# Projection pieces inside the sample mixer, and a routing spread behind the first gathers, in a hybrid retention, attention and PEER kernel

## The chip, the cores and the metric

The kernel runs on one core of one Trainium2 chip. The metric is device time in microseconds. Five engines matter: PE (TensorE, matmuls, with its weight loads as PEld), DVE (VectorE), ACT (ScalarE), POOL (GpSimd) and SP (SyncE, which here issues DMAs). Sixteen DMA engines move data between HBM and the core. All arithmetic on tensors is fp32 except comparison tables in bf16.

## What is computed

One layer over 1024 prompt frames and 8 x 16 sample frames of running streams, D = 1024. It is cut to what the change touches:

```python
z = rmsnorm(x) @ w_in                  # 1024 x 2816: q, k, v, gate of 8 retention heads, q, k, v of attention
x = x + concat(gate * groupnorm(retention), windowed_attention) @ w_out
h = rmsnorm(x)
q = (h @ w_q).reshape(T, 8, 2, 128)    # PEER: 8 heads, 2 sides
s = einsum('tpsd,psnd->tpsn', q, keys)
s1, i1 = top_k(s[:, :, 0], 16); s2, i2 = top_k(s[:, :, 1], 16)
sc, sel = top_k(s1[..., :, None] + s2[..., None, :], 16)   # over 256 sums
eidx, gate = expert numbers of sel, softmax(sc)
act = gelu(einsum('td,tpkd->tpk', h, u_tab[eidx]))
x = x + einsum('tpk,tpkd->td', gate * act, v_tab[eidx])
y = rmsnorm(x)
```

Each token picks 8 x 16 = 128 experts, each a row of 2048 floats (u and v side by side).

## The kernel before

**Tiles and rounds.** The 1152 tokens are nine tiles of 128 tokens, one token a partition: first the sample tile (j = 0), then eight prompt tiles (j = 1 to 8). For every tile the choices 0 to 127 are worked off one by one: POOL issues an indirect DMA (`gather`, L621) that brings one expert row a token, 1 MB, into one of 7 ring buffers; DVE multiplies and sums it with h (`dot_choice`, L1557), ACT makes gelu and gate (`weigh_choice`, L1202, L1204), and either DVE adds the weighted v part to y (L1600) or ACT spreads the weight on a diagonal (L1210) and PE adds by matmul (L1046). Which of the two is a fixed table: in the first round (tile 0) DVE adds choices below 100 and the even ones below 112, PE the rest. Those 128 choices of a tile are called a round here, a choice a slot.

**The order.** Each engine runs its own program through the same numbered steps (`run`). Step `G0 + n` with `G0` = 170 is slot n, in which choice n is worked; the steps 0 to 169 ahead of it hold the sample tile's front alone. Everything else is written as threads that name the step at which each piece is due. Within an engine a thread's piece goes behind the choice of that step. The tables `AT_SAMPLE`, `AT_FIRST` (tile 1) and `AT_PROMPT` (tiles 2 to 8) hold these steps; those of tiles 1 and later count from the first slot of the tile before, since tile j's front runs during round j - 1. What an engine waits for are semaphores, so a step sets order, not time.

**A front** is the mixer (rotary products, transposes, retention, windowed attention, w_out: L976) and the router (queries with w_q: L1019, scores with the keys: L995, top 16 of each side: `top16`, then `route`). The sample mixer alone has small products for its eight streams: scores with the cached keys (L842, 32 matmuls), with the states (L884, 32) and with the cached values (L938, 16). An fp32 matmul stands as two instructions in the profile. The sample tile's routing is done in two parts (`parts(0)`): r = 0 for heads 0 to 3, needed by choice 0, and r = 1 for heads 4 to 7, needed by choice 64.

**The input projection z** is cut in 54 groups (`Z_GROUPS`) of a tile and a slice of 512 columns (one slice has 256): 0 to 5 are the sample tile, 6 to 11 tile 1, and the 42 from 12 on the tiles 2 to 8, slice by slice. A group is 8 matmuls (L795) in one of two psum banks; ACT takes it (L1087) and from group 6 on stores it to HBM, from where a front loads it (L683). The weight slices come in 14 loads into five slots (`W_SLOT`): loads 4 and 5 serve groups 6 and 7, load 6, which lies in ring buffers 2 and 3, group 8, load 7 group 9, load 8 group 10 and load 9 group 11. A load waits for the last group of the one before it in its slot.

**Ring and waits in the first round.** Six buffers are used, n mod 6. Gather 2 waits for group 8, gather 4 for the last query product of the sample tile, gather 6 and on for the add of the choice that had the buffer. Tile 1's queries use w_q in single sides; after the last z group SP loads w_q whole (8 MB, L738) for the tiles from 2 on.

## Time and profile before

| | us |
|---|---|
| median of 3 runs | 3294.16 |
| lowest and highest | 3288.2, 3297.01 |
| the profiled execution | 3301.16 |
| its span, first to last instruction | 3299.4 |
| mean granted TensorE clock | 0.958 |

The page gives busy shares of the engines over the span: PE 85%, DVE 69%, ACT 39%, POOL 45%. A share is an average over stages with different limits, and a busy PE is not PE at its peak. The windows view shows the stages; the view of one line in windows counts its instructions there, and so tells which choice an engine had reached: a dot leaves two records, the product and the read of its sum. The chain in order of time names what the end of a stretch hung on.

### The profile page before, as it was taken

To read this page: it belongs to the slowest core of one execution; us is meant where nothing else is said; L and a number is where in the kernel's file an instruction comes from. 1 tells how busy PE (TensorE), PEld (TensorE's weight loads), DVE (VectorE), ACT (ScalarE), POOL (GpSimd) and SP (SyncE) were. 2 spreads that over 40 slices of the span, in tenths; PEclk is the share of its full clock that TensorE was granted. 3 is DMA by queue.
4 is the path that set the end of the run, shared out by engine and by line. 5 is a ranking of instruction groups with operands and counts; after the bars stand their busy time and mean duration, and the time that the engine had idled before them with its cause. 6 is when DMAs were issued, how large, how long until landed. Compare 5 with 4: busy or idle time off the path is not lost.

```text
span 3299.4 us, 30018 instructions
## 1 busy us (share of the span) xinstructions
PE 2816.1 (85%) x9006; PEld 1417.0 (43%) x9006; DVE 2262.8 (69%) x5240; ACT 1296.3 (39%) x3805; POOL 1468.6 (45%) x1211
## 2 busy tenths in 40 slices
PE   8988999788978897889788978897889788977887
PEld 6745454344524452445244523452345244522222
DVE  1479778466876687678766876787668766875444
ACT  2123224353345434543454345434543454343333
POOL 5124433244644564446344644564446444643332
PEclk8898999899999999999999999999999999999999
DMA  9389999999999999999999999999999999999998
GB/s 381 122 322 400 379 401 377 370 403 412 421 418 406 415 421 415 402 414 421 416 405 413 421 418 406 415 421 415 407 412 421 418 404 417 421 418 422 422 421 354
DMA packets 189893, 1317.03 MB, mean 399 GB/s; under 512 B 22033, under 2 KB 24721, under 8 KB 38033
## 3 DMA queue, kind: packets, MB, share of 16 engines
q0 software_dynamic: 165888, 1208.03, 89.1%
q1 hardware_dynamic: 16496, 94.52, 7.2%
q10 hardware_dynamic: 7344, 12.55, 1.0%
q8 instruction: 71, 1.16, 0.1%
q14 instruction: 94, 0.76, 0.1%
HBM read 1296.27 MB, written 19.66 MB: 399 GB/s over the span
## 4 chain that ended last, share of the span: by engine, by line
DMA 42%; PE 33%; DVE 10%; ACT 9%; issue 5%; POOL 1%; ACTq 0%; SPq 0%; DVEq 0%; POOLq 0%
DMA ring_sb<-uv,expert_sb 41%; PE psum L1046 17%; PE psum L795 8%; DVE ring_sb L1557 5%; DVE y_sb L1600 3%; PE psum L1019 2%; ACT diag_sb L1210 2%; ACT weight_sb L1204 2%; ACT L1202 1%; ACT weight_sb L1202 1%; ACT front_sb L1115 1%; DMA ring_sb<-w_q 1%; PE psum L976 1%; POOL ring_sb L621 1%; PE psum L893 1%
## 5 line engine op out<-in xcount | busy, mean ns | idle before, releaser
L1046 PE MATMUL psum<-ring_sb,diag_sb 128*128 128x512 f32 x3784 | 1867.6, 627 | 422.3 <-ACT diag_sb L1210 421.4
L621 POOL DMA_INDIRECT ring_sb<-uv,expert_sb x1152 | 1414.1, 1228 | 1767.6 <-PE psum L1046 1335.1
L1557 DVE SCALAR_TENSOR_TENSOR ring_sb<-ring_sb,h_sb 128x1024 f32<-128x1024 f32 x1152 | 1408.7, 1223 | 797.9 <-DMA ring_sb<-uv,expert_sb 786.2
L1046 PEld LDWEIGHTS psum<-ring_sb,diag_sb 128*128 128x128 f32 x3784 | 681.6, 196 | 1402.2 <-ACT diag_sb L1210 818.8
L1202 ACT ACTIVATE weight_sb<-weight_sb 128x1 f32<-128x1 f32 x1152 | 232.8, 202 | 1574.8 <-DVE ring_sb L1557 1565.4
L1210 ACT ACTIVATE diag_sb<-ident_sb,weight_sb 128x128 f32<-128x128 f32 x946 | 379.7, 401 | 72.7 <-PE psum L1046 42.6
L1204 ACT ACTIVATE weight_sb<-weight_sb,gate_sb 128x1 f32<-128x1 f32 x1152 | 339.2, 294 | 37.4
L1600 DVE SCALAR_TENSOR_TENSOR y_sb<-ring_sb,weight_sb,y_sb 128x1024 f32<-128x1024 f32 x191 | 245.0, 1283 | 76.8 <-ACT weight_sb L1204 76.8
L1019 PEld LDWEIGHTS psum<-front_sb,pool_sb 128*128 128x128 f32 x1952 | 248.1, 192 | 87.8 <-issue 85.1
L795 PE MATMUL psum<-pool_sb 128*128 128x512 f32 (+1 forms) x672 | 282.6, 573 | 0.0
L1019 PE MATMUL psum<-front_sb,pool_sb 128*128 128x128 f32 x1952 | 251.2, 275 | 2.2 <-ACT front_sb L1150 2.2
L795 PEld LDWEIGHTS psum<-pool_sb 128*128 128x128 f32 x672 | 129.9, 198 | 128.1 <-issue 124.7
L976 PE MATMUL psum<-w_out_sb,front_sb 128*128 128x512 f32 x288 | 126.3, 595 | 6.2 <-ACT front_sb L1139 6.2
L1557 DVE DVE_READ_ACCUMULATOR ring_sb<-ring_sb,h_sb 128x1 f32 x1152 | 95.6, 83 | 0.0
L976 PEld LDWEIGHTS psum<-w_out_sb,front_sb 128*128 128x128 f32 x288 | 54.1, 190 | 77.5 <-issue 65.5
L1087 ACT ACTIVATE gain_final_sb<-psum,x_rstd_sb 128x512 f32<-128x512 f32 (+1 forms) x48 | 31.1, 648 | 119.6 <-PE psum L795 109.1
L1202 ACT ACT_TABLE_LOAD x48 | 61.6, 1283 | 3.9 <-ACT gain_final_sb L1087 3.2
L1419 DVE FIND_INDEX8 front_sb<-front_sb 128x8 uint32<-128x128 f32 (+1 forms) x216 | 56.9, 263 | 0.0
L1420 DVE MATCH_REPLACE8 front_sb<-front_sb 128x128 f32<-128x128 f32 (+1 forms) x216 | 54.8, 254 | 0.0
L1432 DVE FIND_INDEX8 front_sb<-front_sb 128x8 uint32<-128x128 f32 (+1 forms) x216 | 52.9, 264 | 0.0
L1244 DVE COPY held_sb<-held_sb 128x1 f32<-128x1 f32 x270 | 40.4, 150 | 16.4 <-ACT front_sb L1156 15.3
L1019 PE MATMUL psum<-front_sb,ring_sb 128*128 128x128 f32 x352 | 43.6, 279 | 6.1 <-DMA ring_sb<-w_q 6.1
(195 smaller groups left out, 1625.6 us busy)
## 6 DMA issues: line engine op xcount, KB each, us to landing
pool_sb<-w_in SPq DMA_DIRECT2D x9, 2048.0 KB, 11.0
ring_sb<-uv,expert_sb POOLq DMA_INDIRECT x1152, 12.1
ring_sb<-w_q SPq DMA_DIRECT2D x22, 512.0 KB, 9.9
front_sb<-z SPq DMA_DIRECT2D x8, 1408.0 KB, 10.4
z<-gain_final_sb ACTq DMA_DIRECT2D x40, 256.0 KB, 7.6
pool_sb<-w_q SPq DMA_DIRECT2D x4, 2048.0 KB, 21.9
pool_sb<-w_q SPq DMA_DIRECT2D x10, 512.0 KB, 8.7
x_sb<-x SPq DMA_DIRECT2D x9, 512.0 KB, 8.2
```

The costliest lines, as they stand in the source:

```text
L621: eng.indirect_dma_start(out=uv[SLOT[n]], out_offset=None, in_=dr["uv"], in_offset=bass.IndirectOffsetOnAxis(ap=expert[:, j % 2, k:k + 1], ...
L795: mm = eng.matmul(bank(g % 2)[:, 0:w], tokens[j][:, k, :], rows[:, k, :], start=(k == 0), stop=(k == KC - 1))
L976: mm = eng.matmul(bank(6 + n), catT[:, k, :], w_out[:, k, n * BANK:(n + 1) * BANK], start=(k == 0), stop=(k == KC - 1))
L1019: mm = eng.matmul(out, rows[:, k, :], hT[:, k, :], start=(k == 0), stop=(k == KC - 1))
L1046: mm = eng.matmul(bank(b + half), diag[d % DIAGS][:, :], uv[SLOT[n]][:, D + half * BANK:D + (half + 1) * BANK], start=first, stop=last)
L1202: eng.activation(weight[:, one], weight[:, one], ACT.Gelu_apprx_tanh).then_inc(gl_ready, 1)
L1204: eng.activation(weight[:, one], weight[:, one], ACT.Copy, scale=gate[:, j % 2, one]).then_inc(weight_ready, 1)
L1210: eng.activation(diag[d % DIAGS][:, :], ident[:, :], ACT.Copy, scale=weight[:, one])\
L1419: eng.max_index(where16[:, g, 0:8], best16[:, g, 0:8], values[:, g, :])
L1420: last = eng.match_replace(spare[:, g, 0:values.shape[2]], best16[:, g, 0:8], values[:, g, :], LOWEST)
L1557: eng.scalar_tensor_tensor(out=u, in0=u, scalar=1.0, in1=h[:, :], op0=ALU.mult, op1=ALU.mult, accum_out=weight[:, k:k + 1]).then_inc(dot_r ...
L1600: eng.scalar_tensor_tensor(out=(x if d < moved else y)[:, :], in0=uv[SLOT[n]][:, D:2 * D], scalar=weight[:, k:k + 1], in1=(x if d <= moved ...
```

## The change

1. Groups 6 and 7 (tile 1, slices 2 and 3) are no longer two halves at steps 143 to 146, but eight pieces of one matmul each, due at 41 to 58 and 58 to 82, between the small products of the sample mixer, which get steps of their own inside their loops. ACT takes them at steps 124 and 125. Group 8 goes to 143 and 144, right behind the sample tile's queries; groups 9 to 11 to slots 0 to 5, taken by ACT in slots 3, 5 and 7. Groups 12 and on begin in slot 6 instead of 2, with the same spacing, so the last ends in slot 119 instead of 115.
2. Routing r = 1 of the sample tile (sides 2 and 3, candidates, route) goes from steps 138 to 162 into slots 1 to 18, one piece of `top16` a slot.
3. Tile 1's front starts (load of z) in slot 20 instead of 4; its whole mixer is 16 slots later, its queries come every 2 slots from 67 instead of every 2.5 from 51, its routing ends in slot 121 instead of 115.
4. The ring order of the first round is 0, 1, 4, 5, 2, 3, and the two waits are swapped with it: gathers 2 and 3 wait for the queries, gathers 4 and 5 for group 8. `IN_X` goes from 6 to 10: so many of the first sums are kept in x before y is used, which holds tile 1's tokens until group 11. The reciprocal for the other tiles' norms is made at step 121, before the first `top16`, instead of 123.

Tables that also moved in spelling only (`wide` became a pair, `side` explicit) keep their values elsewhere.

```diff
-SLOT = [n % RING_FIRST if n < CHOSEN else ...
+SLOT = [(0, 1, 4, 5, 2, 3)[n % RING_FIRST] if n < CHOSEN else ...
 AT_FIRST = dict(
-    load=4, rope=(8, 9, 10, 11), rota=12, ...
+    load=20, rope=(24, 25, 26, 27), rota=28, ...
-    pick=(((133, 133, 133), (134, 134, 134)), ((153, 154, 155), (157, 158, 159))), gate=(135, 162))
+    pick=(((133, 133, 133), (134, 134, 134)), ((G0 + 15, G0 + 16, G0 + 16), (G0 + 17, G0 + 17, G0 + 18))),
+    gate=(135, G0 + 18), wide=(0, 1), route_wide=(0, 1))
-           + ((143, 144), (145, 146), (147, 148), (149, 150), (151, 152), (153, 154))
-           + tuple((G0 + 2 + 11 * i // 4, G0 + 3 + 11 * i // 4) for i in range(42)))
+           + ((41, 42, 43, 44, 45, 51, 57, 58), (58, 59, 60, 60, 72, 74, 76, 82))
+           + ((143, 144), (G0, G0 + 1), (G0 + 2, G0 + 3), (G0 + 4, G0 + 5))
+           + tuple((G0 + 6 + 11 * i // 4, G0 + 7 + 11 * i // 4) for i in range(42)))
+Z_TAKEN = tuple(124 + g - Z_FIRST if Z_FIRST <= g < Z_FIRST + 2 else due[-1] + (3 if due[-1] < G0 else 2)
+                for g, due in enumerate(Z_SLOTS))
-IN_X = 6
+IN_X = 10
                 if n == 2:
+                    eng.wait_ge(q_psum, SLICES)
+                if n == 4:
                     eng.wait_ge(z_psum, Z_LAST_OF_LOAD[W_SLOT.index(4)] + 1)
-                if n == 4:
-                    eng.wait_ge(q_psum, SLICES)
...
-                    for half in range(2):
-                        yield Z_SLOTS[g][half]
+                    per = KC // len(Z_SLOTS[g])
+                    for piece, due in enumerate(Z_SLOTS[g]):
+                        yield due
...
-                        for k in range(half * KC // 2, (half + 1) * KC // 2):
+                        for k in range(piece * per, (piece + 1) * per):
...
                     for q in range(PAIRS):
+                        yield at(j, "oTr", q)
...
-                    yield Z_SLOTS[g][1] + (3 if Z_SLOTS[g][1] < G0 else 2)
+                    yield Z_TAKEN[g]
...
-                    yield 123 if i else 12
+                    yield 121 if i else 12
```

The order of PE before, in the sample mixer, around the scores with the states (L884); L866 and L893 are transposes:

```order
L866 MATMUL psum<-ident_sb,ring_sb 128x128 x4
L872 MATMUL psum<-kaT_sb,front_sb 128x128 x4
L866 MATMUL psum<-ident_sb,ring_sb 128x128 x4
L872 MATMUL psum<-kaT_sb,front_sb 128x128 x4
L884 MATMUL psum<-front_sb,ring_sb 128x16 x32
L893 MATMUL psum<-ident_sb,front_sb 128x128 x16
L922 MATMUL psum<-ident_sb,ring_sb 128x128
L925 MATMUL psum<-front_sb 128x64 x2
```

The 32 small products stand in one row, with transposes and other products of 64 or 128 columns around them.

The order of PE now at the same place; L892 was L884, L873 was L866, and L801 is the projection (L795 before), in which y_sb holds tile 1's tokens:

```order
L873 MATMUL psum<-ident_sb,ring_sb 128x128 x4
L879 MATMUL psum<-kaT_sb,front_sb 128x128 x4
L801 MATMUL psum<-pool_sb,y_sb 128x512
L873 MATMUL psum<-ident_sb,ring_sb 128x128 x4
L879 MATMUL psum<-kaT_sb,front_sb 128x128 x4
L892 MATMUL psum<-front_sb,ring_sb 128x16 x8
L801 MATMUL psum<-pool_sb,y_sb 128x512
L892 MATMUL psum<-front_sb,ring_sb 128x16 x8
L801 MATMUL psum<-pool_sb,y_sb 128x512 x2
L892 MATMUL psum<-front_sb,ring_sb 128x16 x8
L801 MATMUL psum<-pool_sb,y_sb 128x512
L892 MATMUL psum<-front_sb,ring_sb 128x16 x8
```

Projection matmuls now stand one or two at a time behind every eight small products.

The order of DVE before, at the end of routing r = 1 (expert and gate) and the start of the dots (L1557) and adds (L1600):

```order
L1524 SCALAR_TENSOR_TENSOR expert_sb<-front_sb 128x64
L1527 TENSOR_TENSOR gate_sb<-front_sb,esum_sb 128x64
L1552 SCALAR_TENSOR_TENSOR h_sb<-x_sb,rstd_sb,gain_ffn_sb 128x1024
L1557 SCALAR_TENSOR_TENSOR ring_sb,weight_sb<-ring_sb,h_sb 128x1024 x2
L1600 SCALAR_TENSOR_TENSOR x_sb<-ring_sb,weight_sb,x_sb 128x1024
```

The first dot follows both routings; ACT, too, has all of the groups 6 to 11 ahead of its first weight (L1202).

The order of DVE now, at the end of routing r = 0 and the start of the dots (L1569) and adds (L1612); L1422, L1429 and L1430 are `top16`:

```order
L1536 SCALAR_TENSOR_TENSOR expert_sb<-front_sb 128x64
L1539 TENSOR_TENSOR gate_sb<-front_sb,esum_sb 128x64
L1564 SCALAR_TENSOR_TENSOR h_sb<-x_sb,rstd_sb,gain_ffn_sb 128x1024
L1569 SCALAR_TENSOR_TENSOR ring_sb,weight_sb<-ring_sb,h_sb 128x1024 x2
L1612 SCALAR_TENSOR_TENSOR x_sb<-ring_sb,weight_sb,x_sb 128x1024
L1254 COPY held_sb<-held_sb 128x1
L1422 MAX front_sb<-front_sb 128x8 x4
L1569 SCALAR_TENSOR_TENSOR ring_sb,weight_sb<-ring_sb,h_sb 128x1024
L1612 SCALAR_TENSOR_TENSOR x_sb<-ring_sb,weight_sb,x_sb 128x1024
L1254 COPY held_sb<-held_sb 128x1
L1429 MAX_INDEX front_sb<-front_sb 128x8
L1430 MATCH_REPLACE front_sb<-front_sb 128x128
```

The first dots follow routing r = 0, and a piece of r = 1 stands behind each slot's dot and add; on ACT the groups 9 to 11 come between the weights.

## Rows read from the trace of the kernel before

**Rows 1.** The page: the span, and DMA in 40 slices of it, in tenths.

```profile
span 3299.4 us, 30018 instructions
...
DMA  9389999999999999999999999999999999999998
```

**Rows 2.** Windows; the columns stand in the first row.

```profile
core 0: us, PE busy (x) PEld busy (x) DVE busy (x) ACT busy (x) POOL busy (x), PEclk, DMA share, GB/s
50.00:100.00 50.00, 48.90 (x238) 44.97 (x236) 14.50 (x15) 10.33 (x23) 43.93 (x36) 0.56 0.64 247
100.00:150.00 50.00, 46.89 (x235) 33.57 (x236) 17.29 (x42) 7.38 (x12) 0.00 (x0) 0.89 0.30 99
3150.00:3200.00 50.00, 40.00 (x82) 13.68 (x81) 24.97 (x41) 17.96 (x60) 18.93 (x21) 1.00 1.01 422
```

**Rows 3.** Windows of the dots alone (L1557): busy, records, clock, DMA.

```profile
223.00:373.00 150.00, 57.75 (x94) 0.90 0.96 391
373.00:541.00 168.00, 60.10 (x98) 0.98 1.00 406
541.00:608.00 67.00, 25.69 (x42) 0.97 0.85 307
608.00:656.00 48.00, 8.79 (x15) 0.76 1.01 421
```

**Rows 4.** Windows with the granted clock, columns as in rows 2.

```profile
56.00:110.00 54.00, 51.53 (x244) 49.35 (x244) 16.81 (x22) 11.01 (x25) 38.24 (x31) 0.50 0.58 220
256.00:284.00 28.00, 28.00 (x99) 16.17 (x98) 27.54 (x34) 8.12 (x25) 12.50 (x10) 1.00 1.01 409
289.00:295.00 6.00, 5.18 (x16) 4.15 (x17) 3.07 (x5) 5.93 (x21) 2.38 (x2) 0.50 1.00 415
```

**Rows 5.** Groups, 53 to 110 us, PE: form, count | busy, mean ns | idle.

```profile
L884 PE MATMUL psum<-front_sb,ring_sb 128*128 128x16 f32 x64 | 13.8, 374 | 0.0
L842 PE MATMUL psum<-front_sb,ring_sb 64*128 64x32 f32 x64 | 10.6, 351 | 0.0
```

**Rows 6.** The chain in order of time: start, us, what.

```profile
172.39 27.48 PE psum L795 x64
199.89 9.66 DMA pool_sb<-w_in
209.59 5.42 PE psum L795 x16
```

**Rows 7.** Timeline of SP, the loads of w_in: start, us, what.

```profile
102.78 0.34 SPq L646 DMA_DIRECT2D ring_sb<-w_in  x1
...
179.29 20.93 SPq L646 DMA_DIRECT2D pool_sb<-w_in  x3
```

**Rows 8.** Timeline of POOL: start, us, gather [idle before, releaser].

```profile
175.91 1.12 POOL L621 DMA_INDIRECT ring_sb<-uv,expert_sb  x1 [79.79 <-DVE gate_sb L1527]
...
193.26 0.93 POOL L621 DMA_INDIRECT ring_sb<-uv,expert_sb  x1 [14.99 <-PE psum L795]
...
219.42 1.68 POOL L621 DMA_INDIRECT ring_sb<-uv,expert_sb  x1 [21.43 <-DVE x_sb L1600]
```

**Rows 9.** Timeline of DVE, first dot and first add.

```profile
202.72 1.22 DVE L1557 SCALAR_TENSOR_TENSOR ring_sb<-ring_sb,h_sb 128x1024 f32<-128x1024 f32 x1
...
217.86 1.28 DVE L1600 SCALAR_TENSOR_TENSOR x_sb<-ring_sb,weight_sb,x_sb 128x1024 f32<-128x1024 f32 x1 [12.77 <-ACT weight_sb L1204]
```

**Rows 10.** The page, DMA issues: name, count, us to landing.

```profile
ring_sb<-uv,expert_sb POOLq DMA_INDIRECT x1152, 12.1
```

**Rows 11.** Groups, 373 to 608 us, PE: form, count | busy, mean ns | idle.

```profile
L795 PE MATMUL psum<-pool_sb 128*128 128x512 f32 x398 | 179.7, 601 | 0.0
L1019 PE MATMUL psum<-front_sb,ring_sb 128*128 128x128 f32 x160 | 21.1, 283 | 4.1 <-DMA ring_sb<-w_q 4.1
L1046 PE MATMUL psum<-ring_sb,diag_sb 128*128 128x512 f32 x41 | 20.2, 613 | 3.2 <-ACT diag_sb L1210 3.2
L1019 PE MATMUL psum<-front_sb,pool_sb 128*128 128x128 f32 x96 | 12.8, 276 | 1.1 <-ACT front_sb L1150 1.1
```

More of the change, by code:

```diff
@@ L151 @@
 STEPS_ALL = TILES * CHOSEN
-SLOT = [n % RING_FIRST if n < CHOSEN else (6, 2, 3, 4, 5, 0, 1)[(n - CHOSEN) % RING] for n in range(STEPS_ALL)]
+SLOT = [(0, 1, 4, 5, 2, 3)[n % RING_FIRST] if n < CHOSEN else (6, 2, 3, 4, 5, 0, 1)[(n - CHOSEN) % RING] for n in range(STEPS_ALL)]
 PRIOR, LOADS = [], []
@@ L172 @@
     S=31, gn=(33, 34, 35), gstd=35, ret=(38, 39), cat=40, catT=40, catT_copy=42, y=42, y_per=3, x_load=43, x1=50,
-    ms=51, rstd=54, h=54, hT=54, hT_copy=56, q=56, q_per=2, wide=1, cand=(97, 102), sc_per=1, width=(108,), exp_gate=(109,),
-    rank=(113,), pick=(((111, 112, 113), (115, 116, 117)),), gate=(119,))
+    ms=51, rstd=54, h=54, hT=54, hT_copy=56, q=56, q_per=2, side=(68, 76, 84, 92), cand=(97, 102), sc_per=1, width=(108,),
+    exp_gate=(109,), rank=(113,), pick=(((111, 112, 113), (115, 116, 117)),), gate=(119,), wide=(1,), route_wide=(1,))
@@ L176 @@
 AT_FIRST = dict(
-    load=4, rope=(8, 9, 10, 11), rota=12, qkT=13, qaT=13, qkT_copy=(15, 16), sc=16, sw1=17, scT=18, sw0=18, qTd=19,
-    sm=(20, 21, 22, 23), mx=24, exp=25, pT=(26, 27, 28, 29), pT_copy=(30, 31), st=30, o=31, oa=32,
-    S=33, gn=(34, 35, 36), gstd=36, ret=(37, 38), cat=39, catT=40, catT_copy=41, y=41, y_per=3, x_load=41, x1=47,
-    ms=48, rstd=50, h=50, hT=50, hT_copy=51, q=51, q_per=2.5, wide=1, cand=(100, 103), sc_per=2, width=(106,),
-    exp_gate=(107,), rank=(110,), pick=(((109, 110, 111), (112, 113, 114)),), gate=(115,))
@@ L783, in in_projection @@
                     rows = w_slots[W_SLOT[i]][:, 0:KC * w].rearrange("p (k n) -> p k n", k=KC)
-                    for half in range(2):
-                        yield Z_SLOTS[g][half]
-                        if g == 0 and half == 0:
+                    per = KC // len(Z_SLOTS[g])
+                    for piece, due in enumerate(Z_SLOTS[g]):
+                        yield due
+                        if g == 0 and piece == 0:
                             eng.wait_ge(w_first_half_loaded, 16)
-                        elif half == 0 or g == 0:
+                        elif piece == 0 or g == 0:
                             eng.wait_ge(w_slice_loaded[W_SLOT[i]], 16 * W_TIMES[i])
-                        if half == 0:
+                        if piece == 0:
                             eng.wait_ge(tokens_ready, j + 1)
@@ L839, in mixer @@
                         for g in range(KV):
+                            yield at(j, "swT", 2 * r + g)
+                            if r == 0 and g == 0:
+                                eng.wait_ge(qkT_ready, 4)
+                                eng.wait_ge(kcT_loaded, 16)
                             for b in range(STREAMS):
@@ L936, in mixer @@
                         for b in range(STREAMS):
+                            if b % 4 == 0:
+                                yield at(j, "oTa", 2 * g + b // 4)
+                                if g == 0 and b == 0:
+                                    eng.wait_ge(x_std_ready, 1)
                             own = slice(DEC * b, DEC * (b + 1))
@@ L1435, in router @@
             def router(j):
-                wide = at_table(j)["wide"]
                 yield at(j, "rstd")
@@ L1451, in best_of_side @@
                     some = slice(SLICE * g, SLICE * (g + 1))
-                    base = at(j, "q") + int(SLICE * at_table(j)["q_per"]) * (g + 1) + 4
+                    base = at(j, "side", g)
+                    wide = at_table(j)["wide"][g * len(parts(j)) // SLICES]
                     yield base
@@ L1461, in best_of_head @@
                     some = slice(SLICE * g, SLICE * (g + 1))
+                    wide = at_table(j)["wide"][g * len(parts(j)) // HEAD_SLICES]
                     yield at(j, "cand", g)
@@ L1478, in route @@
                     width_at = at(j, "width", i)
+                    wide = at_table(j)["route_wide"][i]
                     yield width_at
```

36 lines of the change are left out of this document (18 added, 18 removed).

## The prediction

> **What bounds the kernel now.** I read the busy table and the 40 slices first, then the windows, then the chain in order of time. The engines' shares name no bound (TensorE, 85% busy, is pipelined), but the DMA row does: after the fifth slice it stands at 9 in nearly every slice [rows 1]. In the steady part the 16 DMA engines are full at 422 GB/s while DVE is busy half the time [rows 2]. The gathers are 1152 times 1 MB, and the diff changes none of them. So from the second round on (one round is the 128 gathers of a token tile) the time is bytes over bandwidth, and a change can win only where DMA waits for something. That is ahead of dot 128: DMA is 0.64 busy in 50 to 100 us, 0.30 in 100 to 150 [rows 2]. The question is therefore only how much earlier the second round starts. Counting the two records that a dot has, dots 4 to 50 lie in 223 to 373 us, 51 to 99 up to 541, 100 to 120 up to 608, and 121 to 128 up to 656 [rows 3]; there were four dots before 223.
>
> **Part 1, projection pieces in the sample mixer.** From 56 to 110 us TensorE is busy for 51.5 of 54 us at a granted clock of 0.50, its 1.2 GHz level [rows 4]. It had fallen there while the engine ran nothing but small products. The largest groups are 64 instructions of 16 columns in 13.8 us and 64 of 32 columns in 10.6 us [rows 5], about 0.21 us each. The change takes the 16 matmuls of groups 6 and 7 (two instructions each, 0.43 us an instruction by 27.48 us for 64 [rows 6]) and puts one or two between every eight products. Cost at full clock: 32 x 0.43 = 13.8 us added to a stretch that is nearly all TensorE's. Gain: if the clock stays at 2.4 GHz, the 51.5 busy us become 26, so 25.5 are saved. Net 12 us earlier for all that follows. Does it hold? For: in 256 to 284 us wide pieces alternate with products of 64 rows and of 128 and 256 columns, at a clock of 1.00; against: in 289 to 295 us, pieces between transposes with waits ran at 0.50 [rows 4]. The 16-column products are the thinnest material, so I expect one or two short falls, and take 2 us off: **10 us**. The ends are 12 up and, with the low level throughout, pieces at 0.86: 27.5 us added, some 2 of them in waits, so 25 down.
>
> The trace and a rule can be weighed here. The row shows the low clock on an engine with almost no idle time [rows 4]. The Trainium skill (TensorE: Matmul & The Clock Gate, Part 1) says that sustained activity releases the throttle and idleness brings it back. By it this stretch would be fast already and the pieces could only add their length: minus 13.8, plus the 2 us of waits. The trace disagrees on the premise, since busy time did not lift the clock.
>
> What this part takes out behind the router's queries: groups 6 and 7 no longer stand between the last query product and group 8, so group 8, for which gathers wait, ends about 179 instead of 193 us. Their weight loads' successors (two slices, 4 MB, 10 us of DMA at 420) leave right behind the load at 102.8 us, into a stretch where DMA is 0.30 busy, instead of at 179 [rows 2, 7]. TensorE had stood 9.7 us for the next slice [rows 6]; that slice is still late (its buffer frees with group 9), but only a projection waits for it, no dot. ScalarE takes groups 6 and 7 between two query copies, 3 us where it idles over 5; I cost that at nothing. The ring order 0, 1, 4, 5, 2, 3 lets gathers 2 and 3 go without group 8; at the seam gather 129 waits for add 124 instead of 122, at most 2 us and under the load of w_q. IN_X only moves four sums from y to x.
>
> **Part 2, routing of heads 4 to 7 behind the first dots.** Now gather 0 leaves at 175.9, gathers 2 to 5 at 193.3, gather 6 only at 219.4 [rows 8]. DVE does the second routing from 176 to its first dot at 202.7, 25.5 us with the copy of h, and then waits 12.8 us for ScalarE [rows 9]. ScalarE stands in front of its first weight with the projections it must take, up to group 11, whose last piece ends at 215 [rows 6]. In the new order both are gone: the first dot stands right behind the first routing, and groups 9 to 11 are taken in slots 3, 5 and 7. A gather needs 12.1 us in the full stream [rows 10]; with DMA idle I take 9, so dot 0 comes at 185. Slots 0 to 19 then cost DVE 20 x (1.22 + 1.28) = 50 us [rows 9] plus the 25.5 of routing: slot 20 at 260.5, less the 10 of part 1.
>
> **Part 3, the next front from slot 20.** It began in slot 4, at 223. So it starts 37 us later on this count, before part 1. The stretch to the first query (47 slots) is spaced as before, in z groups too: 150 us [rows 3], slot 67 at 411. From there TensorE is the bound: in 373 to 608 it spends 179.7 on z pieces, 33.9 on queries and 20.2 on adds [rows 11], its whole time. Before, 24 groups (at 7.2) lay between the first query and the end of z; now, from slot 67 to 119, 19. That takes 36 off; the adds in these slots are 13 instead of about 10, plus 6. So 235 - 30 = 205, and z ends at 616 instead of 608. DVE is no bound there: 52 slots x 2.5 and some 45 of routing are 175. After z the old kernel takes 48 us for 7.5 dots [rows 3], because 8 MB of w_q go at full DMA (20 us) in between. The new one stands three slots further at that point and needs about 37: dot 128 at **653 against 656**. The routing of the next tile ends six slots later (gate 121, was 115); gather 128 leaves while DMA is full of w_q, 1.01 busy in 608 to 656 us [rows 3], so I cost this at nothing; uncovered it is 6 slots x 2.5 = 15 us.
>
> **Sum.** Parts 2 and 3 give 3 us, since the 20 and more us won at the first dots are mostly spent on routing that now lies in a stretch where DVE is full, and on a front compressed at TensorE's cost. Part 1 gives 10. With 1 or 2 us for the lighter DMA (its 4 MB are gone from 180 to 210) it is 14 or 15. The profiled execution is 3301.2 us (span 3299.4), 7 above the median of 3294.2; against the median the sum is 3280.
>
> **Rivals.**
> 1. The clock stays low in the mixer, on the slow side: 25 down, 4 up: 21 slower, 3315. It decides at whether the thin products with one piece in eight keep the high level; from about a third of the stretch at the low one the gain is gone. Chance 0.10. A variant in which the pieces run fast but the small products gain nothing costs 13.8 - 2 = 12 and gives 4 back, 3302; for it speaks no row, 0.02. It is what the skill's rule of part 1 would make of the change.
> 2. Front and z pieces collide: from slot 67 TensorE carries queries every two slots and late projections, and the routing at 121 comes too late for gather 128, which finds DMA idle. Price 10 to 15: the gain is about 0, 3290 to 3296. For it: TensorE's time is full there already [rows 11]. Chance 0.20. It turns into a loss only with rival 1.
> 3. The first round becomes DMA-bound. It was 0.96, 1.00 and 0.85 busy in its three windows [rows 3]; if the earlier start turns wholly into bytes, the saved DMA idle time is 10 (mixer) + 10 (4 MB moved) + 4 (the hole near 210, where TensorE waited too) and up to 10 of the 0.85 stretch: 34 less, 3260. Against it: the three engines' sums from slot 67 on are nearly equal, and equal sums seldom overlap fully. Chance 0.15.
> 4. The pieces are held: group 6 needs tokens that GpSimd prepares and a bank that group 4 leaves. In the code's order both are made ahead of the sixth group; 0.02, at about 3290.
>
> **How the numbers follow.** Forecast 0.50 at 3280, its own range 3268 to 3292. The range 3257 to 3304 reaches to the 34 us case on one side and to half of the low-clock loss on the other. About 0.3% (10 us) is what a measurement can tell from no change. Faster than that is rival 3 and most of the forecast, with 0.43 of its 0.50: 0.58. Within it lie rival 2, rival 4 and the rest of the forecast: 0.28. Slower: rival 1 and a tail of rival 2: 0.14.
>
> **What would show it.** Granted clock near 1.00 between 56 and 100 us,; gather 0 about 166; DVE without the 12.8 us wait; dot 20 near 250; z ending near 606; dot 128 near 641 to 645, and from there on every tile as long as before. A clock of 0.50 in the mixer makes part 1 wrong. DMA idle just ahead of dot 128 would make part 3 wrong, and a first round at 1.00 DMA share would make the forecast too small.

## The result: slower by a quarter of a per cent

| | before | after |
|---|---|---|
| median, us | 3295.24 (14 runs, 3288.2 to 3308.71) | 3303.88 (14 runs, 3300.1 to 3311.74) |
| ratio after / before | | 1.0025, 95% interval 1.0014 to 1.0037 |
| the profiled execution | 3301.16 | 3306.26 |
| its span | 3299.4 | 3304.4 |
| mean granted TensorE clock | 0.958 | 0.96 |

The forecast was 3280, some 14 us less than before; it came out 8.6 us more. That is just under the 0.3% that the prediction counted as a difference, and the interval leaves out 1, so the sign is sure. The time of 3304 lies on the upper edge of the range.

Lines moved: L801 is the projection (was L795), L849, L892 and L948 are the small products (L842, L884, L938), L1029 the queries, L1056 the adds on PE, L1569 the dot, L1612 the add on DVE, L1097 ScalarE's taking of a projection group, L626 the gather.

Windows of the kernel after, columns as in [rows 2]; the first row answers to the first of [rows 4], the next two to those of 50 to 150 us in [rows 2], the last to the steady part.

```profile
56.00:110.00 54.00, 52.90 (x249) 38.88 (x248) 13.11 (x15) 8.94 (x22) 37.58 (x31) 0.72 0.46 175
50.00:100.00 50.00, 50.00 (x214) 35.09 (x212) 9.15 (x9) 8.40 (x21) 43.26 (x35) 0.69 0.62 239
100.00:150.00 50.00, 46.45 (x246) 31.36 (x246) 19.04 (x31) 8.72 (x13) 0.00 (x0) 1.00 0.40 156
3150.00:3200.00 50.00, 39.99 (x82) 13.62 (x82) 24.99 (x41) 17.97 (x60) 19.01 (x21) 1.00 1.01 422
```

The clock is better than before (0.72 against 0.50) and far from the 1.00 forecast. The steady part is as it was: what changed lies ahead of the second round, as the prediction had it.

The start of the dots, POOL's and DVE's timeline of the kernel after (compare [rows 8] and [rows 9]):

```profile
183.15 1.90 POOL L626 DMA_INDIRECT ring_sb<-uv,expert_sb  x1 [87.69 <-DVE gate_sb L1539]
...
190.33 1.25 POOL L626 DMA_INDIRECT ring_sb<-uv,expert_sb  x1 [0.30 <-issue]
196.51 0.94 POOL L626 DMA_INDIRECT ring_sb<-uv,expert_sb  x1 [4.92 <-DVE x_sb L1612]
```

```profile
189.55 1.23 DVE L1569 SCALAR_TENSOR_TENSOR ring_sb<-ring_sb,h_sb 128x1024 f32<-128x1024 f32 x1 [5.49 <-DMA ring_sb<-uv,expert_sb]
```

Part 2 does what it says. Gather 0 leaves 7.2 us later than before, since the whole sample front is later, yet dot 0 comes 13.2 us earlier. Six gathers leave in a row, with none held by group 8 (before, gather 2 stood 14.99 us for it), gather 6 goes at 196.5 instead of 219.4, and the wait of 12.8 us for ScalarE is gone.

The times at which the work got to a point, in us from the start of each profiled execution:

| | before | after | difference |
|---|---|---|---|
| last query product of the sample tile | 170.6 | 177.8 | +7.2 |
| dot 0 | 202.7 | 189.6 | -13.1 |
| dot 20 | 269.0 | 263.2 | -5.8 |
| dot 68 | 437.3 | 422.5 | -14.8 |
| dot 100 | 541.1 | 538.5 | -2.6 |
| dot 120 | 606.7 | 605.6 | -1.1 |
| last projection group, and load of w_q whole | 608.0 | 624.5 | +16.5 |
| dot 128 | 655.8 | 654.0 | -1.8 |
| dot 140 | 685.6 | 691.1 | +5.5 |
| last dot | 3289.4 | 3294.4 | +5.0 |

From dot 140 to the last dot both need 2603 to 2604 us (the kernels of the experiments 2601 to 2610). A lead of 6 to 15 us is there until dot 68 and is spent between slots 68 and 128, where the last projection group is 16.5 us late. Dot 128 is not yet behind, but the load of w_q is issued only 29.4 us ahead of it instead of 47.8, and the 12 dots from 128 to 140 take 37.1 us instead of 29.8. Waits of PE in 200 to 310 us, then in 460 to 625 us, kernel after: line, releaser, us in total, times, longest.

```profile
PE psum L801 <- ACT gain_final_sb L1097: 17.3, 5, 6.2
PE psum L824 <- DVE front_sb L1311: 9.2, 1, 9.2
PE psum L830 <- DVE front_sb L1322: 1.6, 1, 1.6
...
PE psum L1029 <- DMA pool_sb<-w_q: 5.5, 1, 5.5
PE psum L1056 <- ACT diag_sb L1220: 1.1, 1, 1.1
```

The same view of the kernel before has no wait of L795 for ScalarE. Now TensorE stands 17.3 us there in front of projection groups whose psum bank ScalarE has not yet emptied. ScalarE empties it in a given slot, hence behind a given dot; the front that used to lie between the groups comes 16 slots later. From 460 us on it is the other way round. Pieces of the chain in order of time, kernel after:

```profile
515.51 3.44 PE psum L801 x8
518.95 0.89 PE psum L1029 x8
519.84 0.89 PE psum L1005 x8
520.73 3.44 PE psum L801 x8
524.17 1.78 PE psum L1029 x16
525.95 3.44 PE psum L801 x8
...
588.83 1.59 ACT front_sb L1172
...
621.04 3.43 PE psum L801 x8
624.48 1.73 PE psum L1056 x4
626.46 0.94 POOL ring_sb L626
```

From 515 us to the last group the chain leaves TensorE only once, for 7.9 us from 588.8, when it runs through ScalarE: this stretch is set by TensorE. That the 17 us idle early are what is missing late is a theory at this point, not yet shown.

### The profile page after: what moved, and what is told of

It is laid out like the page before. It is cut to its first block, busy times and chain, and to the rows that moved or that the text cites. A ratio compares the mean times of both kernels' runs of the same rounds, so it can differ in the third digit from the quotient of the medians.

```text
span 3304.4 us, 30018 instructions
## 1 busy us (share of the span) xinstructions
PE 2814.9 (85%) x9006; PEld 1410.2 (43%) x9006; DVE 2260.2 (68%) x5240; ACT 1295.1 (39%) x3805; POOL 1438.5 (44%) x1211
## 4 chain that ended last, share of the span: by engine, by line
DMA 42%; PE 27%; DVE 10%; ACT 9%; issue 5%; POOL 1%; ACTq 0%; DVEq 0%; SPq 0%; POOLq 0%
DMA ring_sb<-uv,expert_sb 41%; PE psum L1056 17%; DVE ring_sb L1569 5%; PE psum L801 4%; DVE y_sb L1612 3%; ACT diag_sb L1220 2%; ACT weight_sb L1214 2%; PE psum L1029 1%; ACT L1212 1%; ACT weight_sb L1212 1%; ACT front_sb L1125 1%; POOL ring_sb L626 1%; DMA pool_sb<-w_q 0%; PE psum L901 0%; ACT front_sb L1172 0%
## 5 line engine op out<-in xcount | busy, mean ns | idle before, releaser
L1056 PE MATMUL psum<-ring_sb,diag_sb 128*128 128x512 f32 x3784 | 1867.3, 627 | 413.5 <-ACT diag_sb L1220 412.4
L626 POOL DMA_INDIRECT ring_sb<-uv,expert_sb x1152 | 1384.1, 1201 | 1803.3 <-PE psum L1056 1366.8
L1569 DVE SCALAR_TENSOR_TENSOR ring_sb<-ring_sb,h_sb 128x1024 f32<-128x1024 f32 x1152 | 1407.7, 1222 | 816.1 <-DMA ring_sb<-uv,expert_sb 806.0
L1056 PEld LDWEIGHTS psum<-ring_sb,diag_sb 128*128 128x128 f32 x3784 | 682.9, 196 | 1389.7 <-ACT diag_sb L1220 798.1
L801 PE MATMUL psum<-pool_sb 128*128 128x512 f32 (+1 forms) x672 | 286.2, 577 | 14.3 <-ACT gain_final_sb L1097 14.3
L1029 PEld LDWEIGHTS psum<-front_sb,pool_sb 128*128 128x128 f32 x1952 | 250.5, 193 | 93.1 <-issue 85.5
L1612 DVE SCALAR_TENSOR_TENSOR y_sb<-ring_sb,weight_sb,y_sb 128x1024 f32<-128x1024 f32 x187 | 239.5, 1281 | 72.0 <-ACT weight_sb L1214 71.9
L1029 PE MATMUL psum<-front_sb,pool_sb 128*128 128x128 f32 x1952 | 253.5, 277 | 6.6 <-DMA pool_sb<-w_q 5.5
L801 PEld LDWEIGHTS psum<-pool_sb 128*128 128x128 f32 x672 | 130.8, 200 | 143.5 <-issue 139.7
L1569 DVE DVE_READ_ACCUMULATOR ring_sb<-ring_sb,h_sb 128x1 f32 x1152 | 94.1, 82 | 0.0
L1097 ACT ACTIVATE gain_final_sb<-psum,x_rstd_sb 128x512 f32<-128x512 f32 (+1 forms) x48 | 30.9, 645 | 82.5 <-PE psum L801 81.9
L1429 DVE FIND_INDEX8 front_sb<-front_sb 128x8 uint32<-128x128 f32 (+1 forms) x216 | 56.6, 262 | 0.0
L1430 DVE MATCH_REPLACE8 front_sb<-front_sb 128x128 f32<-128x128 f32 (+1 forms) x216 | 54.6, 253 | 0.0
L1029 PEld LDWEIGHTS psum<-front_sb,ring_sb 128*128 128x128 f32 x352 | 43.0, 195 | 9.9 <-issue 6.7
## 6 DMA issues: line engine op xcount, KB each, us to landing
pool_sb<-w_in SPq DMA_DIRECT2D x9, 2048.0 KB, 11.8
```

Of the source, the lines that this page charges most:

```text
L626: eng.indirect_dma_start(out=uv[SLOT[n]], out_offset=None, in_=dr["uv"], in_offset=bass.IndirectOffsetOnAxis(ap=expert[:, j % 2, k:k + 1], ...
L801: mm = eng.matmul(bank(g % 2)[:, 0:w], tokens[j][:, k, :], rows[:, k, :], start=(k == 0), stop=(k == KC - 1))
L1029: mm = eng.matmul(out, rows[:, k, :], hT[:, k, :], start=(k == 0), stop=(k == KC - 1))
L1056: mm = eng.matmul(bank(b + half), diag[d % DIAGS][:, :], uv[SLOT[n]][:, D + half * BANK:D + (half + 1) * BANK], start=first, stop=last)
L1429: eng.max_index(where16[:, g, 0:8], best16[:, g, 0:8], values[:, g, :])
L1430: last = eng.match_replace(spare[:, g, 0:values.shape[2]], best16[:, g, 0:8], values[:, g, :], LOWEST)
```

## Experiments

The theory after these profiles has two halves: (a) the pieces did not keep the clock up in the mixer, so the sample front got longer; (b) the later front leaves TensorE idle early in round one and that comes back at its end. The rivals are that (c) the routing inside the slots costs more than it saves, and (d) the seam at gather 128 does (order of buffers, load of w_q). Ratios are to the kernel before, run beside.

### Groups 6 and 7 back behind the queries

```diff
-           + ((41, 42, 43, 44, 45, 51, 57, 58), (58, 59, 60, 60, 72, 74, 76, 82))
-           + ((143, 144), (G0, G0 + 1), (G0 + 2, G0 + 3), (G0 + 4, G0 + 5))
+           + ((143, 144), (145, 146))
+           + ((147, 148), (G0, G0 + 1), (G0 + 2, G0 + 3), (G0 + 4, G0 + 5))
```

> The changed kernel with part 1 undone: groups 6 and 7 are again two halves each between the last query and group 8 (steps 143 to 148); routing of heads 4 to 7 in slots 1 to 18, the front from slot 20, ring order and z slots as changed. Theory A, the pieces make the sample mixer 7 us longer and that passes through whole: gather 0 back from 183.2 to about 176, total about 3297 (6 to 7 under the changed kernel's 3304), although group 8 and so gathers 4 and 5 come 14 us later than they would. Theory B, the first round is set by its own later part (TensorE from slot 67, w_q load at the seam) and swallows any start: gather 0 at 176 but total 3302 to 3305.

3305.83 us, ratio 1.0037 (1.0024 to 1.0049). That is theory B's side, just above its range; theory A is out. Parts 2 and 3 without the pieces are 12 us slower than the kernel before, where the prediction had them at 3 us of gain.

### The pieces alone

The kernel before with the pieces, group 8 at 143 and 144, groups 9 to 11 at 149 to 154 as before.

```diff
-           + ((143, 144), (145, 146), (147, 148), (149, 150), (151, 152), (153, 154))
+           + ((41, 42, 43, 44, 45, 51, 57, 58), (58, 59, 60, 60, 72, 74, 76, 82))
+           + ((143, 144), (149, 150), (151, 152), (153, 154))
```

> The kernel before with part 1 alone: groups 6 and 7 in pieces in the sample mixer, group 8 right behind the queries, everything else in its old steps. Theory A with the start of the weights as the link: the queries end 7 us later (179.5), but TensorE has 14 us less to do until group 11, so ScalarE's first weight comes at about 208 instead of 217, and the whole kernel is some 8 us faster than before: 3287. Theory B, what counts is the length of the mixer (gather 0 at 183 instead of 176): 7 us slower than before, 3302. Theory C, the first round swallows it: within 2 us of before.

3287.37 us, ratio 0.9979 (0.9968 to 0.9989): 7 us faster than before, as theory A had it. So this part alone helps, though its mixer is longer (below), and the loss is in parts 2 and 3.

### Pieces in pairs

The changed kernel; two matmuls stand together behind every eight products instead of one or two.

```diff
-           + ((41, 42, 43, 44, 45, 51, 57, 58), (58, 59, 60, 60, 72, 74, 76, 82))
+           + ((41, 41, 42, 42, 43, 43, 44, 44), (57, 57, 58, 58, 59, 59, 60, 60))
```

> The changed kernel with the sixteen pieces in pairs, two behind every eight products of the scores with the cached keys and with the states, none elsewhere. Tests whether thin material in between sets the clock: if two wide products behind eight small ones hold the high level, the stretch 57 to 98 us stays at 1.00, gather 0 comes at about 174 and the total is 8 to 9 under the changed kernel, 3295. If the clock falls in between all the same, gather 0 stays at 181 to 185 and the total at 3301 to 3306.

3297.64 us, ratio 1.0012 (1.0001 to 1.0023), between the two cases: 6 us less than the changed kernel by the medians, 4 by the ratios, by the place of 16 matmuls alone. The intervals of the two ratios overlap, so the gain is likely and not certain. The window of 56 to 110 us, columns as in [rows 2], with pairs, then in the kernel with the groups back behind the queries:

```profile
56.00:110.00 54.00, 51.53 (x301) 37.67 (x300) 22.41 (x32) 12.02 (x26) 38.23 (x31) 0.97 0.69 267
```

```profile
56.00:110.00 54.00, 51.53 (x267) 44.56 (x267) 22.59 (x32) 12.02 (x26) 39.01 (x31) 0.68 0.57 214
```

At 0.97 the 51.5 busy us hold 301 matmul records; after the change 52.9 us at 0.72 hold 249. Timeline of PE, kernel after, where single pieces stand between the small products:

```profile
55.40 1.97 PE L849 MATMUL psum<-front_sb,ring_sb 64*128 64x32 f32 x16
57.30 1.94 PE L801 MATMUL psum<-pool_sb,y_sb 128*128 128x512 f32 x2
59.17 3.62 PE L849 MATMUL psum<-front_sb,ring_sb 64*128 64x32 f32 x16
...
79.28 1.11 PE L801 MATMUL psum<-pool_sb,y_sb 128*128 128x512 f32 x2
80.23 2.38 PE L892 MATMUL psum<-front_sb,ring_sb 128*128 128x16 f32 x16
82.45 3.76 PE L801 MATMUL psum<-pool_sb,y_sb 128*128 128x512 f32 x4
86.00 3.43 PE L892 MATMUL psum<-front_sb,ring_sb 128*128 128x16 f32 x16
```

and with pairs:

```profile
79.34 1.96 PE L801 MATMUL psum<-pool_sb,y_sb 128*128 128x512 f32 x4
81.14 1.85 PE L892 MATMUL psum<-front_sb,ring_sb 128*128 128x16 f32 x16
82.85 1.96 PE L801 MATMUL psum<-pool_sb,y_sb 128*128 128x512 f32 x4
84.65 1.85 PE L892 MATMUL psum<-front_sb,ring_sb 128*128 128x16 f32 x16
```

Eight small products take 1.85 us at the high level and 3.43 at the low one, two pieces 1.96 and 3.76. After the change the clock falls in each of the two runs of small products (it is 0.52 in 57 to 71 us and 0.51 in 81 to 98), and the pieces themselves then run at half speed.

One execution does not settle how well either holds. The kernel of the ring order below has the changed kernel's mixer, the one with groups spaced closer at first has that with pairs; their windows:

```profile
56.00:110.00 54.00, 52.45 (x283) 38.38 (x283) 14.78 (x23) 11.21 (x26) 38.27 (x31) 0.84 0.57 214
```

```profile
56.00:110.00 54.00, 51.53 (x292) 38.81 (x291) 20.03 (x28) 11.01 (x25) 38.23 (x31) 0.87 0.66 253
```

The granted clock is 0.50, 0.50, 0.53, 0.68 and 0.68 in the five kernels without pieces, 0.72, 0.72, 0.72 and 0.84 in the four with single ones, and 0.87, 0.91, 0.97, 0.97 and 0.97 in the five with pairs.

### Pairs alone, and pairs with projection groups spaced closer at first

The kernel before with the pairs; then the same with this:

```diff
-           + tuple((G0 + 2 + 11 * i // 4, G0 + 3 + 11 * i // 4) for i in range(42)))
+           + tuple((G0 + n, G0 + n + 1) for n in [2 + 5 * i // 2 if i < 20 else 52 + 3 * (i - 20) for i in range(42)]))
```

> The kernel before with the sixteen pieces in pairs, nothing else. Pieces alone gave 3287.4 against 3294.1, pairs took 6 off the changed kernel. If both add, as they do when pairs shorten the mixer by holding the clock and the pieces shorten what TensorE has to do in the first round: 3281. If only the first-round work counts: 3287.

> pairs_only with the z groups from slot 2 on spaced by 2.5 slots up to slot 50, where TensorE has idle time, and by 3 behind it, where it has none; the last still ends in slot 116. If TensorE's time between first query and last z group paces the first round: 2 groups less there, up to 10 us, so 3272 to 3278. If the early slots cannot take them (DMA and DVE are full there): 3280 to 3285.

3286.13 us, ratio 0.9987 (0.9975 to 0.9999), and 3286.92 us, ratio 0.9984 (0.9971 to 0.9997). The first is the second case of its expectation, the second misses both of its cases. Both beat the kernel before, barely clear of noise; neither can be told from the single pieces alone. On this kernel the pairs' clock gives no measured gain over the singles, which stays unexplained.

### The projection groups closer, and the ring order at the seam

Two edits of the changed kernel, one each.

```diff
-           + tuple((G0 + 6 + 11 * i // 4, G0 + 7 + 11 * i // 4) for i in range(42)))
+           + tuple((G0 + 6 + 13 * i // 5, G0 + 7 + 13 * i // 5) for i in range(42)))
```

```diff
-SLOT = [... else (6, 2, 3, 4, 5, 0, 1)[(n - CHOSEN) % RING] for n in range(STEPS_ALL)]
+SLOT = [... else (6, 4, 5, 2, 3, 0, 1)[(n - CHOSEN) % RING] for n in range(STEPS_ALL)]
```

> The changed kernel with the 42 groups from slot 6 spaced by 2.6 instead of 2.75 slots, so that the last ends in slot 113 instead of 119. If the late end of z and with it the late load of w_q (624.6 us instead of 608) costs the 5 to 7 us that the changed kernel loses between dot 100 and dot 140, it regains most of them: total about 3298, w_q issued near 610. If TensorE's full time from slot 67 is the bound, groups taken earlier only hold up the queries and the dots: total 3303 to 3308.

> The changed kernel with the ring order from choice 128 on at 6, 4, 5, 2, 3, 0, 1, so that gather 129 waits for add 122 and no longer for add 124. My count of the prediction: at most 2 us, 3302 to 3304. If the seam's order holds the next round's gathers and with them DMA: 3298 to 3300.

3309.19 us, ratio 1.0046 (1.0029 to 1.0062), just above its second case, and 3303.87 us, ratio 1.0031 (1.0017 to 1.0044), its first. With closer groups the last one ends at 606 us instead of 624.5, but dot 120 comes at 621 instead of 605.6. That the groups then stand in front of adds and queries on TensorE is likely, and wasn't tested. The ring order changes nothing that can be measured; (d) falls as far as the buffers go.

### Part 3 alone

The kernel before with tile 1's front from slot 20 and the groups from slot 6 (the tables of the change, no pieces, both routings ahead of slot 0).

> The kernel before with part 3 alone: tile 1's front 16 slots later with its new spacing (queries every 2 slots from 67, gate 121), z groups from slot 6, w_q load after them; routing of heads 4 to 7 ahead of the first dot, no pieces, ring order as before. The runs so far put parts 2 and 3 together at +12 us (no_pieces 3305.8 against 3294.1). If the later front is the cost and the spread routing earns some 10 us back at the start of the dots, this kernel is the slowest of all: 3312 to 3318. If the spread routing is the cost (DVE's pieces between dots), the front's place is worth nothing: 3293 to 3297.

3304.31 us, ratio 1.004 (1.0026 to 1.0053), which is neither of the two cases. That is a loss of the size of the whole change's, without part 2 and without the pieces. Rival (c) is not needed.

### Part 3 split in two

The front from slot 20 with the groups from slot 2; and the groups from slot 6 with the front from slot 4.

> The kernel before with tile 1's front from slot 20 alone: the projection groups from 12 on begin in slot 2 as before, and nothing is in pieces or spread. It splits the 10 us that the later front and the later groups cost together (3304.3 against 3294.1). Theory A (the front's lateness costs: its queries and routing are pushed against the end of the round, beside the last projections): 3302 to 3306, with the last group's end near 605 and the gathers behind dot 120 late all the same. Theory B (the groups cost: TensorE has nothing to do in slots 0 to 6 and never gets that time back, so the last group and the load of w_q come later): 3294 to 3297, since the groups stand where they stood.

> The kernel before with the projection groups from 12 on begun in slot 6 instead of 2 alone, all of tile 1's front where it was. Theory B: 3301 to 3305, most of the 10 us. Theory A: 3294 to 3298; four slots are some 10 us of later groups, of which the lighter end of the round gives most back. A third: each costs some 5 us, 3299 both.

3313.88 us, ratio 1.0061 (1.0041 to 1.008), and 3299.42 us, ratio 1.0017 (1.0006 to 1.0028). The late front alone costs 20 us (14 to 26 by the interval), twice theory A's price; the later groups cost 5.5 alone, the third case, and with them the late front costs 10 and not 20. The first of these kernels invites a comparison, since its profiled sample front ends where that of before does (170.2 against 170.6 us). Windows from the last query product of the sample tile to the end of the last group, columns as in [rows 2]: the kernel before, then this one.

```profile
170.60:608.00 437.40, 402.94 (x1279) 218.14 (x1280) 359.06 (x788) 143.49 (x364) 158.50 (x122) 0.95 0.94 374
```

```profile
170.20:623.40 453.20, 402.56 (x1279) 218.22 (x1280) 356.02 (x783) 143.44 (x364) 158.26 (x122) 0.94 0.92 361
```

The same 1279 matmul records, the same 403 us of work, the same clock within 0.01: the stretch is 15.8 us longer, and all of it is idle time of TensorE (34.5 and 50.6 us, length less busy). Its waits in 200 to 310 us:

```profile
PE psum L800 <- ACT gain_final_sb L1096: 17.2, 2, 14.1
PE psum L823 <- DVE front_sb L1310: 7.8, 1, 7.8
```

The 14.1 us are not a gap that a missing front left. Timelines of SP, DVE and PE at the place, late front with groups from slot 2:

```profile
262.72 0.33 SPq L650 DMA_DIRECT2D pool_sb<-w_in  x1
263.16 0.38 SPq L687 DMA_DIRECT2D front_sb<-z  x1
```

```profile
274.80 1.23 DVE L1568 SCALAR_TENSOR_TENSOR ring_sb<-ring_sb,h_sb 128x1024 f32<-128x1024 f32 x1 [5.66 <-DMA ring_sb<-uv,expert_sb]
...
281.23 1.23 DVE L1568 SCALAR_TENSOR_TENSOR ring_sb<-ring_sb,h_sb 128x1024 f32<-128x1024 f32 x1 [4.00 <-DMA ring_sb<-uv,expert_sb]
```

```profile
286.99 5.93 PE L800 MATMUL psum<-pool_sb 128*128 128x256 f32 x16 [14.07 <-ACT gain_final_sb L1096]
```

SP issues a slice of w_in and right behind it the loads of tile 1's front, z and two tables, while DMA is 1.02 busy at 423 GB/s (265 to 287 us). The gathers land late, the dots wait for them, ScalarE's taking stands behind the third such dot, and TensorE waits for ScalarE. In the changed kernel the same loads of the front leave at 261.0 us and the slice at 274.6, and no dot up to dot 67 waits more than 3.3 us for its gather. Dot 20 to dot 67 takes 172.0 us here, 156.4 us with both halves of part 3, and 156.7 in the kernel before. So some 15 of the 20 us go with this meeting of loads, and later groups make the late front cheaper since they put the slice behind the front's loads (262.9 and 204.8 us in part 3 alone). This is read from the traces; no run moves the loads alone.

### Spread routing, with and without

The kernel with pairs, but both routings ahead of slot 0, with the old ring order, waits and first sums, and groups 9 to 11 at 149 to 154.

> The changed kernel with the pieces in pairs, but all four heads 4 to 7 routed before round one as in the kernel before (ring order, waits and first sums too); groups 9 to 11 at steps 149 to 154. Beside the kernel with pairs and everything else of the change (3297.6) it shows what the spread routing does alone. If the earlier first dots are given back by the later front: 3296 to 3299, no difference. If they do win a few us that the later front hides: 3301 to 3304. If the routing inside the slots costs more than the wait it removes: 3291 to 3295.

3300.19 us, ratio 1.0019 (1.0006 to 1.0032), beside 1.0012 (1.0001 to 1.0023) with the routing spread. By the medians part 2 is worth 2.5 us, but the intervals overlap, and without pieces (no pieces against part 3 alone) it is 1.5 us the other way: no gain is shown. Dot 0 comes at 199.3 us, in the kernel with pairs at 177.9; dot 20 comes at 251.7 and 251.3. The lead of 21 us, 3 of it from the earlier end of the queries, is spent within the first twenty slots, on the routing that now lies in them.

### An attempt to fill the idle time

The kernel with pairs; the first eight groups every two slots, where the front does not run yet.

```diff
-           + tuple((G0 + 6 + 11 * i // 4, G0 + 7 + 11 * i // 4) for i in range(42)))
+           + tuple((G0 + s, G0 + s + 1) for s in [6 + 2 * i if i < 8 else 22 + 26 * (i - 8) // 9 for i in range(42)]))
```

> The changed kernel with the pieces in pairs (3297.6), and of the projection groups from 12 on the first eight come every two slots, in slots 6 to 20, where tile 1's front does not yet run; the rest come every 26/9 slots, so that the last stands in slot 117 or 118. In the changed kernel TensorE stands 17.3 us between 205 and 310 us in front of projection groups held by ScalarE's taking of the one before, which is spaced by slots; from 440 to 625 us it has hardly a gap. Theory (that idle time, left by the front that came 16 slots later, is the price): the 17.3 us fall to some 5, and of these 10 to 14 us most come back, 3286 to 3291. If TensorE's idle time there was cover for something else (DMA at 1.0 with the next slice of weights still on its way, or DVE's dots with the routing between them), the wait only changes its name from ScalarE to the load of w_in: 3295 to 3300.

3297.86 us, ratio 1.0019 (1.0007 to 1.0031): no gain. The wait did not shrink, it gathered in one place. PE's timeline at the place, then PE's and DVE's waits in 200 to 310 and 200 to 620 us:

```profile
257.08 3.69 PE L801 MATMUL psum<-pool_sb 128*128 128x256 f32 x16 [0.78 <-ACT gain_final_sb L1097]
275.98 6.41 PE L801 MATMUL psum<-pool_sb 128*128 128x256 f32 x16 [15.21 <-ACT gain_final_sb L1097]
```

```profile
PE psum L801 <- ACT gain_final_sb L1097: 19.1, 5, 15.2
...
DVE front_sb L1301 <- DMA mode_sb<-mode_tab: 8.3, 1, 8.3
```

At 264 us DVE, which works in order, stood 8.3 us with its rotary product until a table of the front had come. SP had issued that load right behind a slice of w_in at 248.3, into a full DMA: the meeting of loads that the late front with groups from slot 2 has too. No dot, so no taking by ScalarE and no next group followed in that time. The time is that of the expectation's second case, by a load other than the one named. This run takes no idle time away, so whether filling it would bring the time back isn't shown, and theory (b) stays unproven. The front with its old start and the routing spread wasn't tried: its first load waits for both routings.

## Why the prediction was wrong

Where each kernel's time went, from the profiled executions. The median's difference is between kernels run beside each other.

| kernel | queries end at | from there to last group | of it TensorE busy / idle | last group to dot 140 | median, us to before |
|---|---|---|---|---|---|
| before | 170.6 | 437.4 | 402.9 / 34.5 | 77.6 | |
| after | 177.8 | 446.7 | 399.7 / 47.0 | 66.6 | +8.6 |
| no pieces | 161.2 | 457.6 | 411.8 / 45.8 | 66.7 | +11.8 |
| part 3 alone | 159.3 | 454.2 | 409.5 / 44.7 | 66.7 | +10.3 |
| late front, groups from 2 | 170.2 | 453.2 | 402.6 / 50.6 | 77.7 | +20.0 |
| groups from 6, old front | 168.5 | 447.9 | 406.2 / 41.7 | 66.7 | +5.5 |
| pairs | 165.9 | 447.7 | 398.3 / 49.4 | 66.7 | +3.6 |
| pieces alone | 176.5 | 424.7 | 389.3 / 35.4 | 77.1 | -6.7 |

The first column holds for one execution each and scatters: five kernels whose mixer has the order of before end their queries at 170.6, 161.2, 159.3, 170.2 and 168.5 us, as the clock recovered at 111, 86 and 103, 84 and 101, 111 and 109 us. The four with single pieces have 177.8, 176.5, 173.1 and 173.2, the five with pairs 165.9, 163.6, 171.4, 163.4 and 169.0. The means are 166.0, 175.2 and 166.7.

**The bound.** Right. From dot 140 on both kernels take the same time, 2603 to 2604 us, DMA is 1.01 busy in the steady part of both, and everything was decided ahead of the second round.

**The sum, term by term.** The forecast's own steps against the profiled executions, us. The last forecast, 66.8, is 37 to dot 128 and the 29.8 that the kernel before needs from there to dot 140.

| | forecast | after | no pieces | part 3 alone | late front, groups from 2 | pieces alone | before |
|---|---|---|---|---|---|---|---|
| queries end at | 160.6 | 177.8 | 161.2 | 159.3 | 170.2 | 176.5 | 170.6 |
| from there to dot 0 | 14.4 | 11.8 | 12.0 | 32.2 | 32.1 | 30.3 | 32.1 |
| dot 0 to dot 20 | 75.5 | 73.6 | 84.5 | 61.3 | 61.4 | 55.7 | 66.3 |
| dot 20 to dot 67 | 150.5 | 157.0 | 157.2 | 156.4 | 172.0 | 157.0 | 156.7 |
| dot 67 to last group | 205.0 | 204.3 | 203.9 | 204.3 | 187.7 | 181.7 | 182.3 |
| last group to dot 140 | 66.8 | 66.6 | 66.7 | 66.7 | 77.7 | 77.1 | 77.6 |

By these terms dot 140 was forecast at 672.8 us and came at 691.1. Of the 18.3 us, 17.2 are the end of the queries and 6.5 the stretch from dot 20 to dot 67; the other terms give 5.4 back. (The medians miss by more, 23 us: the profiled execution before is 6 us above the median of its 14 runs, the one after 2.)

**Part 1, the clock: the step that failed first, and by most.** I put the pieces at 10 us earlier, by a clock near 1.00 with "one or two short falls" worth 2 us. The falls came and lasted 14 and 17 us, and the queries end 7 us later than before; between the means over kernels it is 9. The named ends were 12 up and 25 down; it fell between them. I had asked "does it hold?" and answered without a row with eight thin products between wide ones. The pairs show that the mechanism named was real (0.87 to 0.97), though they too, with 13.8 us more to do, only end their queries where the old order does.

That the pieces alone are still 7 us faster, near my -10, is luck: it comes by another way. With groups 6 and 7 gone from behind the queries, the stretch from the queries' end to dot 20 is 86.0 us instead of 98.4. The forecast had seen 8.5 of this (98.4 to 89.9), but booked it to the routing of part 2.

The Trainium skill (TensorE: Matmul & The Clock Gate, Part 1) ties the fast clock to sustained activity. These windows show 51.5 to 52.9 busy us of 54 at 0.50, 0.68, 0.72 and 0.97, so busy time does not tell them apart here; the measurement decides.

**Part 2.** Right in each movement: gathers 2 to 5 at once, no 12.8 us wait, dot 0 early. It was to be spent later, and it was, within twenty slots: no gain is shown. Dot 20 was forecast near 250 and came at 263, which is 250 plus the 17 by which the queries end later than I had them, less 4.

**Part 3, the second miss.** The failed sentence is that the stretch to the first query "is spaced as before, in z groups too: 150 us". It takes 156 to 157 us in the kernels of the table with a late front, but for the one with the meeting of loads. In the changed kernel that is 6.5 us more than forecast, over twice the 3 us that parts 2 and 3 were to gain. Windows of 47 slots each, the kernel before from dot 4 to dot 51, from where the 150 came, then the kernel after from dot 20 to dot 67:

```profile
223.70:375.00 151.30, 128.72 (x426) 76.66 (x425) 133.39 (x185) 49.80 (x145) 64.39 (x48) 0.90 0.96 391
```

```profile
263.20:420.20 157.00, 129.55 (x423) 76.75 (x422) 133.21 (x185) 49.96 (x146) 62.75 (x48) 0.90 0.96 386
```

DVE has the same 185 instructions and 133 us of work in both. What grew are its waits: for gathers from 4.3 to 8.3 us, for the weights of ScalarE from 3.0 to 8.3, while that for a product of TensorE fell from 8.6 to 6.5. Spacing in slots keeps DVE's work; it does not keep its waits. Why they are longer 16 slots later stays open.

The rest of part 3 was sized right: from slot 67 on, TensorE's sum gave 205 and 204.3 us were measured. TensorE's 17.3 us in front of groups held by ScalarE are real, but they are not shown to be the price: the stretch behind them took what its work was costed at, with or without pieces.

Without pieces parts 2 and 3 cost 12 us, where I had 3 of gain. The table tells why: 6.5 to 7 us are the stretch from dot 20, and dots 0 to 20 take 84.5 instead of 73.6 us, as groups 6 and 7 stand again between the queries and group 8, for which gathers wait. My sum for parts 2 and 3 had these groups already gone. The three parts do not add up one by one, so what each is worth depends on the others.

**The w_q stretch.** Right to dot 140: I had 11 us less, and last group to dot 140 fell from 77.6 to 66.6. Dot 128 was the wrong mark, though. It was to be 37 us behind the last group and "from there on every tile as long as before"; it is 29.5, and the 7.3 us come between dots 128 and 140. Nothing more is lost at the seam. Groups that begin four slots later pay 10.8 us from dot 67 to the last group (193.1 in the kernel with groups from 6 and the old front, against 182.3) and get 10.9 back here.

**Rivals.** Rival 1 (low clock, 3315) came true for half of the stretch, and it was right that the mixer's gain is gone then. Rival 2 (front and groups collide, the gain about 0) comes near the size of the outcome and misses its way: from slot 67 on the time was as costed, and DMA was 1.01 busy in the 29.5 us ahead of dot 128, not idle. Rival 3 is refuted by DMA's share: 0.93 from queries' end to last group against 0.94 before. The loss is rival 1 in part and a stretch of part 3 that no rival named.

## What to carry to other kernels

Before a piece of work is moved to a later place, list what each engine, DMA too, will wait for there, and not only the work: the same 133 us of DVE's work took 157 us instead of 151 sixteen slots later. Look in the order of the DMA issues for loads that come to stand side by side: a slice of weights and a front's loads issued within 1.4 us of each other held TensorE for 14.1 us. Where small and wide matmuls are to be mixed for the clock, try the grain (here one wide matmul or two behind eight small ones) before the rest of the change is built on it. Let the sum count what the moved work frees where it was, once, and under the part that frees it. Take as the last mark of a sum one behind which both kernels really take the same time.

## What was not expected of the hardware

- One matmul of 512 columns behind eight small products did not hold TensorE's clock (0.72 in 56 to 110 us, 0.84 in one kernel of four), two came nearer (0.97 in three kernels of five, 0.87 in the worst), at about equal busy time (52.90 and 51.53 of 54 us). The pairs also leave no piece for later in the mixer, so the grain is not all that differs.
- With the same order of instructions in the mixer, the 0.50 stretch ended at 111 us in one execution and at 86 in another, so one profile's sample front is uncertain by some 11 us (159.3 to 170.6 us at the queries' end). Medians are needed for a statement on this part. What sets it stays open.
- A load of a small table, issued behind a slice of w_in into a DMA at 1.0, held DVE for 8.3 us, and through DVE's order the dots, ScalarE and, for 15.2 us, TensorE. In a second kernel the same neighbours made gathers land late (dots waited 5.7 and 4.0 us for them), and TensorE stood 14.1 us.
